# A decoder layer's MLP as three fp32r products of high and low parts, the weights split on ScalarE and VectorE

## The chip, the cores and the metric

The kernel runs on all 8 cores of one Trainium2 chip, one program, with no exchange between the cores. The metric is the device time in microseconds of the slowest core. The kernel before took 454.79 us, the median of 3 runs (454.39 to 455.24).

## The reference

One layer of a conditioned hybrid decoder (DEPTH = 1, D = 1024) for two groups of tokens that use the same weights: a prompt of 1024 positions, and 8 sequences of 8 new positions with cached keys and values. Everything is float32.

```
mod = silu(c) @ ada_w + ada_b                 # six pieces of 1024: shift, scale, gate, twice
x  = LN1(alpha*x + g1 * MIX(x*(1+s1)+b1))     # conv, pooling and forgetting attention, gated and merged
h2 = x*(1+s2) + b2
a, b = split(h2 @ w_gate_up)                  # 1024 -> 2 x 2816
f  = (silu(a) * b) @ w_down                   # 2816 -> 1024
x  = LN2(alpha*x + g2 * f)
```

Only the two matrix products of the MLP (w_gate_up, w_down) and the last twelfth of `mod` (part of the gate g2) are computed differently by the change.

## The kernel before

Each core has its own 128 prompt positions and one sample sequence of 8 new ones, N = 136 columns in all. Activations lie with channels on the partitions: h2 is [128, 8, 136], 8 tiles of 128 channels. Every core computes the keys and values of the whole prompt for itself, then queries, convolution, pooling, attention, gates, the branches, the output projection, the first layer norm, the MLP and the second layer norm. All of it is written by hand for each engine's queue, with semaphores; there is no planner. What an engine does next is the order of its own block of code.

**Weights.** SP loads the weights in chunks (`CHUNKS`, `LOADS_AT`), most of them 2 MB, into six slots of 16 KB per partition: E0, E1, L0, L1, L2, L3. The chunk that follows in a slot is issued when the semaphore `w_used`, which PE counts up at the end of each chunk, says that the one before it is done (`CHUNK_BEFORE`, L354). The last chunks are eleven pieces of gate-up weights `("gu", i)` (2 MB: 1024 rows, 256 columns of a and 256 of b) and eleven of down weights `("dn", i)` (1 MB: 256 rows, 1024 columns), and between them the last two pieces of the modulation weights, `("ada", 10)` and `("ada", 11)`. Gate-up piece 0 goes to E1, 1 to L0, modulation piece 11 to L1; then dn 0, gu 2, dn 1, gu 3, dn 2, gu 4, ... go round L2, L3, E0, E1, L0, L1. Gate-up piece 4 therefore follows modulation piece 11 in slot L1.

**The MLP on PE.** `first_hidden()` multiplies gate-up piece 0, tile after tile of h2 as they become ready; `hidden(i)` does the others: 4 tiles t of 128 output channels by 8 tiles k, 32 products of a 128×128 weight tile with 136 columns, into PSUM banks 4 to 7; `down(i)` does 8 by 2 = 16 products into banks 0 to 3, which collect over all pieces. The order is first_hidden, then hidden(i), down(i−1) for i = 1 to 10, then down(10). Float32 products are issued as two pairs of weight load and matmul each. ScalarE takes the silu of the a half (`sil`, L686) when `a_done` says that tiles 0 and 1 are there, VectorE multiplies it with the b half (`ff`, L993). A product of a chunk waits for the chunk itself (`taken`).

**The modulation.** Piece 10 is multiplied on PE (`ada`, L1032: 8 tiles by 4 groups, float32). Piece 11 belongs to `ADA_BY_DVE`: VectorE makes the weighted sums of its rows in 16 steps (`ada_sums`, L773 and L775) behind ff(0) and ff(1), and PE only adds up over the partitions (`ada_rows`, L1047, 16 matmuls) ahead of hidden(3). In both cases ScalarE copies the row out (`modrow_copy`), PE transposes it (`ada_t`), and VectorE adds the bias (`modulation`). PE waits for `modrow_copy(11)` ahead of tile 2 of hidden(3), since both use bank 7.

**The first layer norm.** VectorE adds the residual tile by tile (`residual`, L950 and L952) as tiles of the output projection come (wo 0, wo 1); PE takes the mean of tiles 0 to 3 (`mean`, L1336) ahead of the last tile of wo 1 and of tiles 4 to 7 behind it; VectorE centres, ScalarE squares and takes the root (`norm`), PE takes the variance (L1350), VectorE divides (`divide`, L969) and makes h2 (L983, L984). `zerow`×`ndr` products (L1363, L1415) clear banks.

The keys and values (L1083, L1163) are already computed in the way that the change brings to the MLP: operands are split into fp32r parts, high = the value rounded to fp32r, low = the value less the high part, and each product is the sum high×high + high×low + low×high. Their matmuls have 512 and 260 columns.

Of the kernel before, what the change touches and what calls it, by code (L numbers as in the profile page):

```python
# [25 lines left out]
P = 128  # L26
NCORES = 8
D = 1024
# [95 lines left out]
SUM_BEFORE = {6: 4, 7: 5, 9: 8, 11: 9}  # L124
# [20 lines left out]
def build(nc, a, out):  # L145
    with ExitStack() as ctx:
# [32 lines left out]
        cst = S("cst", [P, NCST])  # L179
        hown = S("hown", [P, KD, NX])  # L180
        o = S.off
# [5 lines left out]
        adasum[9] = adasum[11] = adasum[8]  # L187
        kown = S("kown", [P, HP, N])
        vnew = S("vnew", [DS, HALF])
        vlow = S("vlow", [DS, 2 * VF])  # L190
        modrow = S("modrow", [P, 2 * P])
# [61 lines left out]
        R = Region(r_h + KB16 + 4 * 5 * T + 4 * NP, 4 * 2 * NT * (CST + N))  # L253
        sil = [R(f"sil{i}", [P, 2, N]) for i in range(2)]
        ff = [R(f"ff{i}", [P, 2, N]) for i in range(2)]
# [16 lines left out]
        sq, h2, x1 = R("sq", [P, KD, N]), R("h2", [P, KD, N]), R("x1", [P, KD, N])  # L272
        rstd, sd = R("rstd", [P, N]), R("sd", [P, N])
        slot_at = [r_e, r_e + KB16, r_w2, r_h, r_k, r_k + KB16]
        slot = [Region(o, KB16)(f"slot{i}", [P, KB16 // 4]) for i, o in enumerate(slot_at)]

# [12 lines left out]
        def modcol(t, c):  # L289
# [13 lines left out]
            a_done sil_done ff_done dn_done r2_done y_done y2_done  # L303
# [7 lines left out]
        def chunk_view(c):  # L311
            kind = c[0]
            v = slot[SLOT[c]]
# [186 lines left out]
        def _(act):  # L500
# [165 lines left out]
            modrow_copy(9)  # L666
            act.wait_ge(s["xown_in"], 16)
# [30 lines left out]
        def _(dve):  # L698
# [271 lines left out]

            dve.wait_ge(s["ax_done"], 1)
# [4 lines left out]
            centre(0)  # L976
            dve.wait_ge(s["ab_done"], KD // 2 + 1)
# [40 lines left out]
        def _(pe):  # L1018
# [7 lines left out]
            def ada(j, tiles=range(KD)):  # L1026

                w = taken(("ada", j))
                pe.wait_ge(s["modrow_done"], mods_after(j) - 1)
                for k in tiles:  # L1030
                    for g in range(4):
                        m = mm(ps[32 * g:32 * g + 2, 6, 0:P], ct[:, k, :], w[:, k, g * P:(g + 1) * P], start=k == 0, stop=k == KD - 1)  # L1032
# [323 lines left out]
            def first_hidden():  # L1356

                w = taken(("gu", 0))
# [5 lines left out]
                for k in range(KD):  # L1364
                    pe.wait_ge(s["h2_done"], 2 * k + 2)
                    if k == KD // 2:
                        ada_t(10)
                    for t in range(4):
                        m = mm(ps[:, 4 + t // 2, (t % 2) * N:(t % 2 + 1) * N], w[:, k, t * P:(t + 1) * P], h2[:, k, :],  # L1369
                               start=False, stop=k == KD - 1 and t % 2 == 1)  # L1370
# [4 lines left out]
            def hidden(i):  # L1375
                free = [("ff_done", i - 1)] if i >= 2 else []
                w = taken(("gu", i))
                for t in range(4):
# [4 lines left out]
                    if i == 3 and t == 0:  # L1383
                        ada_rows(11)
# [6 lines left out]
                    for k in range(KD):  # L1391
                        m = mm(ps[:, b, (t % 2) * N:(t % 2 + 1) * N], w[:, k, t * P:(t + 1) * P], h2[:, k, :], start=k == 0, stop=k == KD - 1)  # L1392
# [4 lines left out]
            def down(i):  # L1397
                w = taken(("dn", i))
                pe.wait_ge(s["ff_done"], i + 1)
                for t in range(KD):  # L1400
                    if i == FFC - 1 and t == KD - 1:
                        mean("r2_done", range(4))
                    for k in range(2):
                        m = mm(ps[:, t // 2, (t % 2) * N:(t % 2 + 1) * N], w[:, k, t * P:(t + 1) * P], ff[i % 2][:, k, :],  # L1404
                               start=False, stop=i == FFC - 1 and t % 2 == 1 and k == 1)
# [141 lines left out]
```

## Time and profile before

The profiled execution took 455.73 us; the slowest core, core 6, has a span of 453.9 us from its first to its last instruction. The cores' spans lie between 440.6 and 453.9 us, their mean granted TensorE clock between 0.975 and 0.992 of 2.4 GHz. All rows are of core 6.

| part of the span of 453.9 us | PE | PE weight loads | VectorE | ScalarE | GpSimd |
|---|---|---|---|---|---|
| busy us | 424.9 | 392.2 | 207.2 | 88.2 | 43.9 |
| share | 94% | 86% | 46% | 19% | 10% |
| instructions | 3603 | 3603 | 389 | 187 | 70 |

| MLP | matmuls | busy us | mean ns |
|---|---|---|---|
| first_hidden, L1369 | 64 | 7.8 | 281 |
| hidden, L1392 | 640 | 75.9 | 279 |
| down, L1404 | 352 | 42.6 | 279 |

Busy time is the time in which at least one instruction of the group runs; matmuls overlap, so the mean of one is longer than the distance from one to the next. A line of the page names the source line, the engine, the operation, the tile written and the tiles read, and for PE the rows and columns of the stationary tile and the shape of the moving one.

### The profile page before, as it was taken

The page shows a single profiled execution, that of the slowest core. Times are in us where ns is not written, and L with a number is a line of the kernel's source. Part 1 is how long each engine was busy: PE and PEld are TensorE (multiplying, and loading weights), DVE is VectorE, ACT ScalarE, POOL GpSimd, SP SyncE. Part 2 cuts the span into 40 slices and gives each one's busy share as a digit, 9 for nine tenths or more (in the row PEclk, how much of TensorE's full clock was granted, in tenths as well). Part 3 has the DMA queues.
Part 4 walks back from the last instruction along what each step waited for, and adds up shares of the span by engine and source line. Part 5 has one row for each costly group of instructions (what it writes and reads, how often), then busy time and mean ns, then how long its engine had stood idle before and what let it go on. Part 6 is the DMA issues. An engine that isn't in the chain of part 4 may idle for free.

```text
span 453.9 us, 8272 instructions; the slowest of 8 cores (440.6 to 453.9 us)
## 1 busy us (share of the span) xinstructions
PE 424.9 (94%) x3603; PEld 392.2 (86%) x3603; DVE 207.2 (46%) x389; ACT 88.2 (19%) x187; POOL 43.9 (10%) x70
## 2 busy tenths in 40 slices
PE   7598999988999999999979999999999999999993
PEld 7265666988999999879969899998999999999992
DVE  0235449999954655585590552424770000000025
ACT  1122327430111612133010421003000000000004
POOL 0000004040001000443430000200400000000000
PEclk9698999998999999999997999999999999999999
DMA  6999992805675985906799989999750999996001
GB/s 129 258 249 305 284 325 77 280 1 185 241 264 153 332 294 212 335 28 227 252 333 332 341 256 322 352 336 367 277 225 25 342 334 328 349 401 264 1 0 49
DMA packets 21380, 109.68 MB, mean 242 GB/s; under 512 B 3832, under 2 KB 12736, under 8 KB 15072
## 3 DMA queue, kind: packets, MB, share of 16 engines
q1 hardware_dynamic: 19456, 102.78, 67.2%
q0 software_dynamic: 976, 4.85, 3.2%
q10 hardware_dynamic: 912, 1.53, 1.1%
q8 instruction: 28, 0.46, 0.4%
q14 instruction: 8, 0.07, 0.1%
HBM read 107.37 MB, written 1.75 MB: 240 GB/s over the span
## 4 chain that ended last, share of the span: by engine, by line
PE 74%; DMA 8%; DVE 7%; SPq 4%; ACT 3%; issue 2%; ACTq 1%; DVEq 0%
PE ps L1193 26%; PE ps L1392 16%; PE ps L1404 9%; PE ps L1163 8%; DMA hx<-in_x 8%; PE ps L1083 4%; SPq L366 3%; DVE adasum L775 2%; PE ps L1369 2%; PE ps L1245 2%; PE ps L1232 1%; DVE slot L775 1%; PE ps L1047 1%; PE ps L1336 1%; SPq L358 1%
## 5 line engine op out<-in xcount | busy, mean ns | idle before, releaser
L1193 PE MATMUL ps<-hown,slot 128*128 128x136 f32 (+2 forms) x704 | 87.3, 285 | 0.0
L1193 PEld LDWEIGHTS ps<-hown,slot 128*128 128x128 f32 x704 | 85.9, 194 | 0.7 <-issue 0.6
L1392 PE MATMUL ps<-h,slot 128*128 128x136 f32 x640 | 75.9, 279 | 0.0
L1392 PEld LDWEIGHTS ps<-h,slot 128*128 128x128 f32 x640 | 74.9, 190 | 0.2 <-issue 0.2
L993 DVE TENSOR_TENSOR ff<-ps,sil 128x272 f32<-128x272 f32 x11 | 4.9, 441 | 93.6 <-PE ps L1392 84.9
L1404 PE MATMUL ps<-ff,slot 128*128 128x136 f32 x352 | 42.6, 279 | 0.0
L1404 PEld LDWEIGHTS ps<-ff,slot 128*128 128x128 f32 x352 | 41.6, 190 | 0.0
L775 DVE SCALAR_TENSOR_TENSOR adasum<-slot,ct,adasum 128x512 f32<-128x512 f32 x49 | 40.8, 833 | 0.0
L1163 PE MATMUL ps<-wvhi,hhi 128*128 128x260 f32 x128 | 37.5, 293 | 0.0
L1163 PE MATMUL ps<-wvhi,hlo 128*128 128x260 f32 x128 | 36.8, 288 | 0.0
L1163 PE MATMUL ps<-wvlo,hhi 128*128 128x260 f32 x128 | 36.7, 286 | 0.0
L775 DVE SCALAR_TENSOR_TENSOR slot<-slot,ct 128x512 f32<-128x512 f32 x49 | 36.4, 743 | 0.0
L1083 PE MATMUL ps<-hhi,wkhi 128*128 128x512 f32 x64 | 21.5, 449 | 7.2 <-DVE hhi L736 6.8
L1163 PEld LDWEIGHTS ps<-wvhi,hhi 128*128 128x128 f32 x128 | 24.8, 194 | 0.9 <-issue 0.8
L1163 PEld LDWEIGHTS ps<-wvhi,hlo 128*128 128x128 f32 x128 | 24.8, 194 | 0.0
L1163 PEld LDWEIGHTS ps<-wvlo,hhi 128*128 128x128 f32 x128 | 24.7, 193 | 0.0
L686 ACT ACTIVATE sil<-ps 128x272 f32<-128x272 f32 x11 | 4.4, 398 | 100.8 <-PE ps L1392 93.3
L1083 PEld LDWEIGHTS ps<-hhi,wkhi 128*128 128x128 f32 x64 | 13.3, 214 | 11.5 <-issue 8.0
L1083 PE MATMUL ps<-hhi,wklo 128*128 128x512 f32 x64 | 21.0, 417 | 0.0
L1083 PE MATMUL ps<-hlo,wkhi 128*128 128x512 f32 x64 | 18.6, 396 | 0.6 <-DVE hlo L741 0.6
L429 POOL TENSOR_TENSOR wvlo<-wvraw,wvhi 128x2080 fp32r<-128x2080 f32 x2 | 10.1, 5044 | 86.8 <-ACT wvhi L538 86.8
L718 DVE TENSOR_TENSOR mod<-ps,vec 128x4 f32<-128x4 f32 x8 | 1.3, 162 | 32.5 <-PE ps L1078 32.5
(225 smaller groups left out, 545.4 us busy)
## 6 DMA issues: line engine op xcount, KB each, us to landing
slot<-in_gu SPq DMA_DIRECT2D x11, 2048.0 KB, 17.6
slot<-in_ada SPq DMA_DIRECT2D x8, 2048.0 KB, 14.3
slot<-in_g SPq DMA_DIRECT2D x6, 2048.0 KB, 10.5
slot<-in_dn SPq DMA_DIRECT2D x11, 1024.0 KB, 14.2
slot<-in_cv SPq DMA_DIRECT2D x3, 2048.0 KB, 10.8
slot<-in_br SPq DMA_DIRECT2D x3, 2048.0 KB, 10.0
hx<-in_x SPq DMA_DIRECT2D x8, 516.0 KB, 16.0
slab<-in_ada SPq DMA_DIRECT2D x4, 1024.0 KB, 16.5
```

The costliest lines, as they stand in the source:

```text
L358: sp.dma_start(slab[k // 2][:, :, cols], a["ada"][k // 2][:, :, cols]).then_inc(done, 16)
L366: sp.dma_start(wkraw[:, :, k, :], a["wk"][:, :, k, :].rearrange("i p n -> p i n")).then_inc(x_in[k], 16)
L429: G.tensor_tensor(lo, raw, hi.bitcast(F32), ALU.subtract).then_inc(s[done], 1)
L775: V.scalar_tensor_tensor(out=to, in0=w[:, k, :], scalar=ct[:, k, c:c + 1], in1=to, op0=ALU.mult, op1=ALU.add).then_inc(s["ada_sum"], 1)
L993: V.tensor_tensor(ff[i % 2][:, :, :], pair(5 + 2 * (i % 2), N), sil[i % 2][:, :, :], ALU.mult).then_inc(s["ff_done"], 1)
L1083: return mm(ps[:, n, :], w[:, p // 2, k, (p % 2) * P:(p % 2 + 1) * P], x[:, k, c * HALF:(c + 1) * HALF], start=start, stop=stop)
L1163: m = mm(ps[0:x.shape[2], at, 0:VF], x[:, k, :], w[:, k, :], start=k == 0 and n == 0, stop=k == KD - 1 and w is wvlo[i])
L1193: m = mm(o, w[:, k, t * P:(t + 1) * P], x[:, k, :], start=k == 0, stop=k == depth - 1)
L1245: m = mm(ps[ROWS[j], 6 + p % 2, 0:OWN], val[:, b, h * HD:(h + 1) * HD], pt[j][:, b, :], start=b == 0, stop=b == KD - 1)
L1369: m = mm(ps[:, 4 + t // 2, (t % 2) * N:(t % 2 + 1) * N], w[:, k, t * P:(t + 1) * P], h2[:, k, :], start=False, stop=k == KD - 1 and t % 2 ...
L1392: m = mm(ps[:, b, (t % 2) * N:(t % 2 + 1) * N], w[:, k, t * P:(t + 1) * P], h2[:, k, :], start=k == 0, stop=k == KD - 1)
L1404: m = mm(ps[:, t // 2, (t % 2) * N:(t % 2 + 1) * N], w[:, k, t * P:(t + 1) * P], ff[i % 2][:, k, :], start=False, stop=i == FFC - 1 and t ...
```

## The change

The MLP's products are written as three fp32r matmuls each. ScalarE copies the weights of every piece to fp32r (`guhi`, two buffers; `dnhi`, one buffer), VectorE subtracts that from the weights in place, in the slot (`slotlo`); h2 and ff are split in the same way. PE waits for the low parts instead of for the chunk. Modulation piece 11 leaves `ADA_BY_DVE`: its 16 steps on VectorE go, and `ada(11)` on PE takes the place of `ada_rows(11)`. `sil` and `ff` move to other memory. The order of the loads is as before.

```
-ADA_BY_DVE = (4, 5, 6, 7, 8, 9, 11)
+ADA_BY_DVE = (4, 5, 6, 7, 8, 9)
...
# ScalarE
+            def gate_up_high(i):
+                act.wait_ge(slot_in[SLOT["gu", i]], 16 * SLOT_TURN["gu", i])
+                if i >= 2:
+                    act.wait_ge(*used("gu", i - 2))
+                elif i:
+                    act.wait_ge(*used("br", 1))
+                else:
+                    act.wait_ge(s["ndr_done"], 3)
+                    act.wait_ge(s["out_lf"], 16)
+                for c in range(2):
+                    k = slice(4 * c, 4 * c + 4)
+                    A.copy(guhi[i % 2][:, k, :], chunk_view(("gu", i))[:, k, :]).then_inc(s["guhi_done"], 1)
+            def down_high(i):
+                act.wait_ge(slot_in[SLOT["dn", i]], 16 * SLOT_TURN["dn", i])
+                act.wait_ge(*(used("dn", i - 1) if i else used("br", 0)))
+                for c in range(2):
+                    A.copy(dnhi[:, c, :], chunk_view(("dn", i))[:, c, :]).then_inc(s["dnhi_done"], 1)
...
+            gate_up_high(0)
+            gate_up_high(1)
             norm(0)
+            for i in range(KD // 2):
+                act.wait_ge(s["h2_done"], 4 * i + 4)
+                A.copy(h2hi[:, 2 * i:2 * i + 2, :], h2[:, 2 * i:2 * i + 2, :]).then_inc(s["h2hi_done"], 1)
             modrow_copy(10)
             for i in range(FFC):
+                if i:
+                    down_high(i - 1)
                 if i == 3:
                     modrow_copy(11)
                 act.wait_ge(s["a_done"], i + 1)
                 if i >= 2:
                     act.wait_ge(s["ff_done"], i - 1)
                 A.activation(sil[i % 2][:, :, :], pair(4 + 2 * (i % 2), N), ACT.Silu).then_inc(s["sil_done"], 1)
+                if i + 2 < FFC:
+                    gate_up_high(i + 2)
+            down_high(FFC - 1)
# VectorE
+            def gate_up_low(i, c):
+                dve.wait_ge(s["guhi_done"], 2 * i + c + 1)
+                k = slice(4 * c, 4 * c + 4)
+                V.tensor_tensor(chunk_view(("gu", i), slotlo)[:, k, :], chunk_view(("gu", i))[:, k, :],
+                                guhi[i % 2][:, k, :].bitcast(F32), ALU.subtract).then_inc(s["gulo_done"], 1)
+            def down_low(i, c):
...
+            gate_up_low(0, 0)
+            gate_up_low(0, 1)
             dve.wait_ge(s["ax_done"], 1)
             for k in range(KD):
+                if k in (2, 4):
+                    gate_up_low(1, k // 2 - 1)
                 dve.wait_ge(*(used("wo", k // 4) if k // 2 % 2 else (s["wo_done"], k // 4 + 1)))
                 residual(k, pair(k // 2, N)[:, k % 2, :], G1, ax, "r_done")
...
+                if k % 2:
+                    h2_low(k // 2)
             modulation(10)
             for i in range(FFC):
+                for c in range(2 if i else 0):
+                    down_low(i - 1, c)
                 if i == 5:
                     modulation(11)
...
                 V.tensor_tensor(ff[i % 2][:, :, :], pair(5 + 2 * (i % 2), N), sil[i % 2][:, :, :], ALU.mult).then_inc(s["ff_done"], 1)
-                if i < 2:
-                    ada_sums(11, range(KD * i, KD * i + KD))
+                dve.wait_ge(s["ff_done"], i + 1)
+                V.tensor_copy(ffhi[i % 2][:, :, :], ff[i % 2][:, :, :]).then_inc(s["ffhi_done"], 1)
+                dve.wait_ge(s["ffhi_done"], i + 1)
+                V.tensor_tensor(fflo[i % 2][:, :, :], ff[i % 2][:, :, :], ffhi[i % 2][:, :, :].bitcast(F32),
+                                ALU.subtract).then_inc(s["fflo_done"], 1)
+                for c in range(2 if i + 2 < FFC else 0):
+                    gate_up_low(i + 2, c)
+            for c in range(2):
+                down_low(FFC - 1, c)
# PE
             def first_hidden():
-                w = taken(("gu", 0))
+                w = guhi[0], guhi[0], chunk_view(("gu", 0), slotlo)
+                pe.wait_ge(s["gulo_done"], 2)
...
-                    pe.wait_ge(s["h2_done"], 2 * k + 2)
+                    pe.wait_ge(s["h2lo_done"], k // 2 + 1)
...
             def hidden(i):
-                w = taken(("gu", i))
+                w = guhi[i % 2], guhi[i % 2], chunk_view(("gu", i), slotlo)
+                pe.wait_ge(s["gulo_done"], 2 * i + 2)
...
                     if i == 3 and t == 0:
-                        ada_rows(11)
+                        ada(11)
...
-                        m = mm(ps[:, b, (t % 2) * N:(t % 2 + 1) * N], w[:, k, t * P:(t + 1) * P], h2[:, k, :], start=k == 0, stop=k == KD - 1)
+                        for n, x in enumerate((h2hi, h2lo, h2hi)):
+                            m = mm(ps[:, b, (t % 2) * N:(t % 2 + 1) * N], w[n][:, k, t * P:(t + 1) * P], x[:, k, :],
+                                   start=k == 0 and n == 0, stop=k == KD - 1 and n == 2)
...
             def down(i):
-                w = taken(("dn", i))
-                pe.wait_ge(s["ff_done"], i + 1)
+                w = dnhi, dnhi, chunk_view(("dn", i), slotlo)
+                pe.wait_ge(s["dnlo_done"], 2 * i + 2)
+                pe.wait_ge(s["fflo_done"], i + 1)
...
+                        for n, x in enumerate((ffhi, fflo, ffhi)):
+                            m = mm(ps[:, t // 2, (t % 2) * N:(t % 2 + 1) * N], w[n][:, k, t * P:(t + 1) * P], x[i % 2][:, k, :],
+                                   start=False, stop=i == FFC - 1 and t % 2 == 1 and k == 1 and n == 2)
```

## Rows read from the trace of the kernel before

**Rows 1.** The page: granted clock by slice; the chain's shares by line.

```profile
PEclk9698999998999999999997999999999999999999
...
PE ps L1193 26%; PE ps L1392 16%; PE ps L1404 9%; PE ps L1163 8%; DMA hx<-in_x 8%; PE ps L1083 4%; SPq L366 3%; DVE adasum L775 2%; PE ps L1369 2%; PE ps L1245 2%; PE ps L1232 1%; DVE slot L775 1%; PE ps L1047 1%; PE ps L1336 1%; SPq L358 1%
```

**Rows 2.** The chain of waits in order of time: start, duration (us), what.

```profile
318.14 4.02 PE ps L1369 x32
...
325.98 7.41 PE ps L1392 x64
333.39 3.71 PE ps L1404 x32
...
348.22 0.55 PE ps L1047 x16
...
434.33 6.95 PE ps L1404 x60
```

**Rows 3.** Groups by line and shape: busy us, mean ns | idle before.

```profile
L1392 PE MATMUL ps<-h,slot 128*128 128x136 f32 x640 | 75.9, 279 | 0.0
...
L741 DVE TENSOR_TENSOR hlo<-hx,hhi 128x1032 fp32r<-128x1032 f32 x8 | 9.8, 1225 | 0.0
...
L538 ACT CAST wvhi<-wvraw 128x2080 fp32r<-128x2080 f32 x2 | 3.9, 1931 | 4.8 <-DMA wvraw<-in_wv 4.8
```

**Rows 4.** One line's instructions, ns min/median/max: fp32r load and matmul, then the transposes' load.

```profile
L1221 PEld LDWEIGHTS ps<-trir,identr x8: 187/188/188, 168.4 to 206.4; 128*128 128x128 f32 x8
L1221 PE MATMUL ps<-trir,identr x8: 220/220/223, 168.7 to 206.6; 128*128 128x128 f32 x8
...
L1232 PEld LDWEIGHTS ps<-cst,prob x64: 137/140/143, 185.9 to 217.6; 128*128 128x128 f32 x64
```

**Rows 5.** Timeline, loads and matmuls of two columns: start us, us, what.

```profile
67.71 0.64 PEld L1078 LDWEIGHTS ps<-selc,modrow 128*128 128x128 f32 x4
...
67.93 0.50 PE L1078 MATMUL ps<-selc,modrow 128*128 128x2 f32 x4
```

**Rows 6.** Timeline of PE after an idle stretch, value products.

```profile
103.69 0.40 PE L1047 MATMUL ps<-adasum,rowsel 128*2 128x128 f32 x8 [3.56 <-DVE slot L775]
...
104.78 0.42 PE L1163 MATMUL ps<-wvhi,hlo 128*128 128x260 f32 x1
105.00 0.42 PE L1163 MATMUL ps<-wvlo,hhi 128*128 128x260 f32 x1
```

**Rows 7.** Stretches: length, PE busy, granted clock, DMA share, GB/s.

```profile
104.00:107.40 3.40, 3.40 (x26) 0.50 0.59 145
...
340.00:348.00 8.00, 8.00 (x71) 1.00 0.01 2
```

**Rows 8.** Timeline of SP's queue: issue of gate-up pieces 0 and 1.

```profile
276.25 0.33 SPq L354 DMA_DIRECT2D slot<-in_gu  x1
...
287.65 0.33 SPq L354 DMA_DIRECT2D slot<-in_gu  x1
```

**Rows 9.** Issue to landing of gate-up pieces 0, 1 and 4, one answer each.

```profile
DMA to landing us min/median/max: 20.8/20.8/20.8
...
DMA to landing us min/median/max: 22.4/22.4/22.4
...
DMA to landing us min/median/max: 10.5/10.5/10.5
```

**Rows 10.** Timeline of the first normalisation: VectorE, then PE.

```profile
298.85 0.35 DVE L950 SCALAR_TENSOR_TENSOR r<-ps,mod,ax 128x128 f32<-128x128 f32 x1 [2.86 <-PE ps L1193]
...
317.06 0.44 DVE L969 TENSOR_TENSOR r<-r,rstd 128x272 f32<-128x272 f32 x1
...
322.38 0.35 DVE L984 TENSOR_SCALAR h<-r,lnA,lnB 128x8 f32<-128x8 f32 x1
...
307.85 1.09 PE L1336 MATMUL ps<-r,meanw 128*128 128x136 f32 x8
...
312.18 1.06 PE L1032 MATMUL ps<-slot,ct 128*2 128x128 f32 x32
```

More of the change, by code:

```diff
@@ L179, in build @@
         cst = S("cst", [P, NCST])
+        o = S.off
         hown = S("hown", [P, KD, NX])
+        h2hi = Region(o, 4 * KD * NX)("h2hi", [P, KD, N], F32R)
         o = S.off
@@ L186, in build @@
         adasum[8] = Region(r_w1 + WVSZ - 4 * HALF, 4 * HALF)("adasum8", [P, HALF])
-        adasum[9] = adasum[11] = adasum[8]
+        adasum[9] = adasum[8]
+        o = S.off
         kown = S("kown", [P, HP, N])
@@ L190, in build @@
         vlow = S("vlow", [DS, 2 * VF])
+        R = Region(o, S.off - o)
+        sil = [R(f"sil{i}", [P, 2, N]) for i in range(2)]
+        ff, fflo = [], []
+        for i in range(2):
+            o = R.off
+            ff.append(R(f"ff{i}", [P, 2, N]))
+            fflo.append(Region(o, 4 * 2 * N)(f"fflo{i}", [P, 2, N], F32R))
         modrow = S("modrow", [P, 2 * P])
@@ L252, in build @@
         sels = R("sels", [P, HP, SG // DS, DS], F32R)
-        R = Region(r_h + KB16 + 4 * 5 * T + 4 * NP, 4 * 2 * NT * (CST + N))
-        sil = [R(f"sil{i}", [P, 2, N]) for i in range(2)]
-        ff = [R(f"ff{i}", [P, 2, N]) for i in range(2)]
+        R = Region(r_h + KB16 + 4 * T, 2 * HSZ - KB16 - 4 * T)
+        ffhi = [R(f"ffhi{i}", [P, 2, N], F32R) for i in range(2)]
+        guhi = [R(f"guhi{i}", [P, KD, HALF], F32R) for i in range(2)]
+        dnhi = R("dnhi", [P, 2, D], F32R)
         R = Region(r_w1, KB16)
@@ L271, in build @@
         R = Region(r_w1, KB16)
-        sq, h2, x1 = R("sq", [P, KD, N]), R("h2", [P, KD, N]), R("x1", [P, KD, N])
+        sq = R("sq", [P, KD, N])
+        o = R.off
+        h2 = R("h2", [P, KD, N])
+        h2lo = Region(o, 4 * KD * N)("h2lo", [P, KD, N], F32R)
+        x1 = R("x1", [P, KD, N])
         rstd, sd = R("rstd", [P, N]), R("sd", [P, N])
@@ L275, in build @@
         slot = [Region(o, KB16)(f"slot{i}", [P, KB16 // 4]) for i, o in enumerate(slot_at)]
+        slotlo = [Region(o, KB16)(f"slotlo{i}", [P, KB16 // 4], F32R) for i, o in enumerate(slot_at)]
         ps = ctx.enter_context(nc.psum_tensor("ps", [P, 8, 512], F32))
@@ L309, in build, with chunk_view @@
         wv_in = [s["wv0_in"], s["wv1_in"]]
-        def chunk_view(c):
+        def chunk_view(c, of=slot):
             kind = c[0]
-            v = slot[SLOT[c]]
+            v = of[SLOT[c]]
             if kind == "br":
@@ L969, in divide @@
                 V.tensor_tensor(x, x, rstd[:, None, :].to_broadcast([P, 2, N]), ALU.mult).then_inc(s["d_done"], 1)
+            def gate_up_low(i, c):
[4 more added lines that the diff above has]
+            def down_low(i, c):
+                dve.wait_ge(s["dnhi_done"], 2 * i + c + 1)
+                V.tensor_tensor(chunk_view(("dn", i), slotlo)[:, c, :], chunk_view(("dn", i))[:, c, :],
+                                dnhi[:, c, :].bitcast(F32), ALU.subtract).then_inc(s["dnlo_done"], 1)
+            gate_up_low(0, 0)
+            gate_up_low(0, 1)
             dve.wait_ge(s["ax_done"], 1)
             for k in range(KD):
+                if k in (2, 4):
+                    gate_up_low(1, k // 2 - 1)
                 dve.wait_ge(*(used("wo", k // 4) if k // 2 % 2 else (s["wo_done"], k // 4 + 1)))
@@ L976, in _, with h2_low @@
             centre(0)
+            def h2_low(i):
+                dve.wait_ge(s["h2hi_done"], i + 1)
+                x = slice(2 * i, 2 * i + 2)
+                V.tensor_tensor(h2lo[:, x, :], h2[:, x, :], h2hi[:, x, :].bitcast(F32), ALU.subtract).then_inc(s["h2lo_done"], 1)
             dve.wait_ge(s["ab_done"], KD // 2 + 1)
@@ L1031, in ada @@
                     for g in range(4):
-                        m = mm(ps[32 * g:32 * g + 2, 6, 0:P], ct[:, k, :], w[:, k, g * P:(g + 1) * P], start=k == 0, stop=k == KD - 1)
+                        m = mm(ps[32 * g:32 * g + 2, b, cols], ct[:, k, :], w[:, k, g * P:(g + 1) * P], start=k == 0, stop=k == KD - 1)
                 if KD - 1 in tiles:
@@ L1368, in first_hidden @@
                     for t in range(4):
-                        m = mm(ps[:, 4 + t // 2, (t % 2) * N:(t % 2 + 1) * N], w[:, k, t * P:(t + 1) * P], h2[:, k, :],
-                               start=False, stop=k == KD - 1 and t % 2 == 1)
+                        for n, x in enumerate((h2hi, h2lo, h2hi)):
+                            m = mm(ps[:, 4 + t // 2, (t % 2) * N:(t % 2 + 1) * N], w[n][:, k, t * P:(t + 1) * P], x[:, k, :],
+                                   start=False, stop=k == KD - 1 and t % 2 == 1 and n == 2)
                         if k == KD - 1 and t == 1:
@@ L1391, in hidden @@
                     for k in range(KD):
-                        m = mm(ps[:, b, (t % 2) * N:(t % 2 + 1) * N], w[:, k, t * P:(t + 1) * P], h2[:, k, :], start=k == 0, stop=k == KD - 1)
+                        for n, x in enumerate((h2hi, h2lo, h2hi)):
+                            m = mm(ps[:, b, (t % 2) * N:(t % 2 + 1) * N], w[n][:, k, t * P:(t + 1) * P], x[:, k, :],
+                                   start=k == 0 and n == 0, stop=k == KD - 1 and n == 2)
                     if t == 1:
```

7 lines of the change are left out of this document (3 added, 4 removed).

## The prediction

> **What bounds the kernel now.** First the page: PE is busy at full clock in nearly every slice, and the lines of the MLP hold 27% of the chain that ended last (16% gate-up, 9% down, 2% the first piece) [rows 1]. Then the chain in order of time: from 318.14 us to the normalisation at the end it stays on PE, piece after piece with nothing between: a gate-up piece takes 7.41 us, a down piece 3.71 us (the last two, stripped of their last tile, 6.95 us), and beside those only 0.55 us for piece 11 of the modulation [rows 2]. So this stretch costs what PE issues. Then the groups: a 136-column float32 product is two matmul instructions; 7.41 us for 64 are 0.116 us each, 0.232 a product [rows 2, 3]. Their mean of 279 ns is latency, overlapped. VectorE and ScalarE have next to nothing to do there, and DMA stood still from 340 to 348 us [rows 7].
>
> **The products.** Each of the 11×(32+16) = 528 products becomes three fp32r matmuls, 1584 in all; before 528×0.232 = 122.5 us. The trace has no fp32r matmul of 136 columns between loads of 128, so I take it apart. Streaming: if float32's two passes over 136 columns take the 116 ns of their spacing, 163 of their 279 ns are latency [rows 3]; one pass over 128 columns would then last 163+55 = 218 ns and two passes 272. The eight fp32r matmuls of 128 columns last 220 [rows 4]: one pass. 136 columns stream in about 58 ns (half of 116). Loading: every matmul has its own weight load, repeated even where the stationary tile is the same as the one before. Loads of 128 columns for fp32r last 187 to 188 ns, while those of the transposes last 140 [rows 4]. How often such loads follow one another is seen where only two columns stream: four matmuls take 0.50 us together, 0.163 of it latency, so they end (0.50−0.163)/3 = 0.11 us apart; their four loads give (0.64−0.19)/3 = 0.15, the first one being early [rows 5]. Bounds: 58 ns (streaming alone) and 0.15. I take 0.110, the row with the same load and the shortest stream. 1584×0.110 = 174.2 us, **+51.7 us**. A gate-up piece becomes 96×0.11 = 10.6 us, a down piece 5.3.
>
> The rule that speaks against this: the load that lasts 140 ns shows that 128 columns can be loaded in less than half the time that I assume, and the fp32r rows at 188 say that it isn't so for them [rows 4]. The Trainium skill (TensorE: Matmul & The Clock Gate, Weight-path perf modes) has a fast weight load that is on for 128 weights of any type but FP32; if fp32r counted as such, the stream would bound the product and rival B hold. The same page (Back-to-back issue gap) gives 81 ns per load and matmul at 128 columns; by it the products would cost 1584×0.081 = 128.3 us, +5.8 instead of +51.7, which is an estimate and rival E.
>
> **What the splits cost beside PE.** For one MLP piece ScalarE copies 2×2048 and 2×1024 elements: 2080 took 1931 ns [rows 3], so 1.9+1.9+0.95+0.95 = 5.7 us, with the silu about 6.1. VectorE subtracts as many; 1032 took 1225 ns [rows 3], so at most 2.4+2.4+1.2+1.2 = 7.2 us, with ff, its high and low part under 8.5. PE's 15.8 us per piece hide both, so I price them at nothing there; were PE at 58 ns (8.4 us a piece), VectorE would be level with it. The loads need 3 MB per 15.8 us, less than before. SP's queue keeps its order; gate-up piece 2 is issued when the output projection's slot is free, some 8 us later by (1) below, and lands long before its turn. Taking the 16 VectorE steps of modulation piece 11 away saves nothing: they lay beside PE.
>
> **Where they are not hidden.** Four places, each from the order of the queues.
> (1) VectorE's `gate_up_low(0, ·)` and `gate_up_low(1, ·)` stand ahead of and inside the first residual. Piece 0 lands at 276.25+20.8 = 297.05 us, piece 1 at 287.65+22.4 = 310.05 [rows 8, 9]. Residuals 0 and 1 came at 298.85 [rows 10]; now they wait for two copies and a subtraction (303.5), which costs nothing yet. But residual 2 stands behind `gate_up_low(1, 0)`: landing 310.05, copy 1.9, subtract 2.3, 314.3. Residuals 2 and 3 end at 315.1; PE's mean of tiles 0 to 3, at 307.85 before [rows 10], waits for them, and the last tile of the output projection (1.9 us) behind it, perhaps at half clock after 6.4 us idle. Meanwhile `gate_up_low(1, 1)` runs to 317.3. Residuals 6 and 7 follow the late tile and end at 319 to 320 instead of 311.7: **+8.0** (bounds 4, if the landing comes early, and 10).
> (2) The first gate-up piece used to start at 318.14, one tile behind the division at 317.06 [rows 10]. Now it wants two tiles, ScalarE's high copy and VectorE's low part: 0.9+0.5+0.45 = **+1.9** (1 to 3).
> (3) `modrow_copy(10)` moves behind the four high copies on ScalarE, and PE's `ada_t(10)` at k = 4 waits for it. VectorE's h2 chain ended at 322.7 [rows 10]; four times a wait of 0.5 and a subtraction of 0.45 put it near 326.5, where PE would be ready at 325.2: **+1.3** (0 to 3).
> (4) Modulation piece 11 takes 64 matmuls on PE; 32 of piece 10 took 1.06 [rows 10], so 2.1 instead of 0.55: +1.6. The large thing is behind it. Gate-up piece 4 goes into the slot of that piece, so it is issued only when `ada(11)` ends. Before, the issue at 348.8 landed 10.5 us later [rows 2, 9] and PE needed it 11.3 us later (7.41+3.71 and a little): just in time. Now ScalarE's order is `gate_up_high(4)`, `down_high(2)`, `modrow_copy(11)`, and PE's hidden(3) stops at its third tile for that last copy. From the end of `ada(11)`: landing 10.5, two copies 3.9, down's two 2.0, modrow 0.3 = 16.7; PE fills 5.3 of it with the first two tiles. A stall of **11.4 us**. VectorE's low parts are done a little later than that, under cover of tiles 2 and 3. After 3.6 us idle the value products ran at half clock for the 3.4 us of one stretch, 0.22 apart [rows 6, 7]; here this costs **+1.7**. (Bounds for the stall: 8 with a faster landing, 16 with a slow one.)
> (5) The last down piece: there is one `dnhi`, so ScalarE starts on it only when down(9) ends: copies 2×0.95, the subtraction of the second half 1.2, signals 0.2, **+3.3** (2 to 6), with nothing to do for PE. For the other pieces a whole gate-up piece (10.6 us) hides this.
>
> **Sum**, against the profiled execution (455.73 us; span 453.9): 51.7+8.0+1.9+1.3+1.6+11.4+1.7+3.3 = 80.9, so 536.6. The median shown is 0.94 lower; the prediction is **536 us**, slower. Its own range is 520 to 556: (1) to (5) can be 10 to 13 less or some 8 more, and PE's spacing 0.107 to 0.117 (−5 to +11).
>
> **Rivals.**
> B, the stream sets the pace: the loads of fp32r hide like those of the transposes, and a matmul takes 58 ns: 91.9 us, −30.6. The waits remain, the one at hidden(3) longer (16.7−2.8 = 13.9): 8.0+1.9+1.3+1.6+13.9+1.7+3.3 = 31.7. Time 456.8, and below before as soon as the waits together are under 30.6 us; that is the point that decides, and I know them to ±8. For it: one pass in the 220 ns. Against: 188 ns of load, not 140. Chance 8%, half of it not slower; times 445 to 470.
> C, the clock: the array streams only half the time, and if the grant falls to 1.2 GHz for the whole MLP, loads and stream double; at that clock 0.22 apart [rows 6]: 1584×0.217 = 344, +221 instead of +51.7, 706 us. Against: the low clock stands in the trace only behind idle PE. 3%.
> D, load and stream add up, 0.11+0.058 = 0.168: 266 us, +143.6, 628 us. Against: at the low clock 260 columns stream in 217 ns and the matmuls start 0.22 apart, loads included [rows 6]. 3%.
> E, loads partly pulled ahead, halfway between 58 and 110: 0.084, 133 us, +10.6, 496 us. Nothing in the rows shows such a spacing between loads of 188 ns. 4%.
> The forecast has 82%. Its range joined with E's gives 496 to 560 for 8 times in 10; B, C and D are outside. A difference under 0.2% (0.9 us) can't be told from none here. Faster 0.03, same 0.02, slower 0.95.
>
> **What would show it.** Gate-up lines: 3×32 matmuls per piece, starting 0.11 apart, in 10.6 us. 60 ns would be B, 0.17 D, a PEclk of 5 throughout C. VectorE's residual 2 waiting for a copy of gate-up piece 1 around 312 us; PE idle some 11 us in the middle of hidden(3), released by the copy of modrow; about 3 us idle ahead of the last down piece, released by VectorE. ScalarE and VectorE busy for 40 to 55% of a piece. If PE stops elsewhere between pieces, I have misread the order of the copies.

## The result: 692 us, half of it at 1.2 GHz

The changed kernel takes 691.91 us (median of 10 runs, 690.57 to 720.59) against 455.01 for the kernel before, measured beside it: a ratio of 1.524, interval 1.518 to 1.529. The forecast was 536 us with a range of 496 to 560, so the sign was right and the size was not. What happened comes closest to rival C, which was priced at 706 us and given 3%. The first four experiments below ran on a chip where the one run of the kernel before took 473.86 us, and their traces show granted clocks of 0.81 ahead of the MLP, so they are read by their stretches.

All eight cores show it: their spans lie between 675.7 and 689.9 us, their mean granted clocks between 0.728 and 0.739 (0.975 to 0.992 before). The profiled execution took 691.7 us. The page of its slowest core, core 7, busy times, granted clock by slice, then groups (busy us, mean ns | idle before):

```profile
PE 641.9 (93%) x4179; PEld 608.5 (88%) x4179; DVE 282.1 (41%) x443; ACT 152.2 (22%) x235; POOL 42.9 (6%) x70
...
PEclk9999998999999999997555556555555555555557
...
L1476 PE MATMUL ps<-h2hi,guhi 128*128 128x136 f32 x320 | 131.0, 409 | 9.8 <-ACT modrow L537 9.8
...
L1476 PEld LDWEIGHTS ps<-h2hi,guhi 128*128 128x128 f32 x320 | 104.5, 327 | 10.3 <-issue 10.3
...
L1491 PE MATMUL ps<-ffhi,dnhi 128*128 128x136 f32 x176 | 73.2, 416 | 3.6 <-DVE slotlo L1026 3.6
```

PE is as busy as before (93%, 94% before), so its busy share doesn't tell the two kernels apart. The row of the clock does: 5, 1.2 of 2.4 GHz, through nearly the whole MLP, where before it was 9 ([rows 1]). A matmul lasts 409 ns and its load 327.

The chain of waits of core 7 in order of time (start, duration, what):

```profile
285.94 21.39 DMA slot<-in_gu
...
307.35 1.91 ACT guhi L694
...
309.27 2.29 DVE slotlo L1020
...
312.01 1.27 PE ps L1416 x4
...
326.01 9.86 PE ps L1451 x48
...
346.23 20.48 PE ps L1476 x96
366.71 10.24 PE ps L1491 x48
...
407.67 3.57 PE ps L1112 x64
...
411.26 9.76 DMA slot<-in_gu
...
426.63 0.17 ACT modrow L537
...
426.94 10.48 PE ps L1476 x48
...
663.99 2.37 DVE slotlo L1026 x2
```

Read against [rows 2]: a gate-up piece takes 20.48 us where it took 7.41, a down piece 10.24 where it took 3.71; between the pieces the chain has the waits that the prediction named, and no others. The spans differ by 689.9−453.9 = 236.0 us:

| part | before | after | difference | forecast |
|---|---|---|---|---|
| the MLP's matmuls | 122.5 | 333.4 | +210.9 | +51.7 and 1.7 |
| start of the first piece | 318.14 | 326.01 | +7.9 | 8.0+1.9 |
| modulation piece 11 on PE | 0.55 | 3.57 | +3.0 | +1.6 |
| PE idle in hidden(3) | 0 | 9.8 | +9.8 | +11.4 |
| wait ahead of the last down piece | 0 | 3.6 | +3.6 | +3.3 |

122.5 is 528×0.232. 333.4 is the sum over the chain: 20.0 for the first piece, 9×20.48+5.9+10.48 for the others, 10×10.24+10.3 for down. The rows add to 235.2.

The timeline of PE where the first piece starts shows the moment of the fall:

```profile
326.01 0.33 PE L1451 MATMUL ps<-h2hi,guhi 128*128 128x136 f32 x1 [2.64 <-DVE h2lo L1043]
...
326.51 0.28 PE L1451 MATMUL ps<-h2lo,guhi 128*128 128x136 f32 x1
326.63 0.28 PE L1451 MATMUL ps<-h2hi,slotlo 128*128 128x136 f32 x1
326.73 0.39 PE L1451 MATMUL ps<-h2hi,guhi 128*128 128x136 f32 x1
326.91 0.42 PE L1451 MATMUL ps<-h2lo,guhi 128*128 128x136 f32 x1
327.13 0.41 PE L1451 MATMUL ps<-h2hi,slotlo 128*128 128x136 f32 x1
```

The first products start 0.11 us apart, as forecast (0.110); then, 0.7 us into the piece, 0.21. PE had been idle for 2.64 us just ahead, waiting for `h2lo`. Stretches of the same core (start:end, length, PE busy with the number of matmuls, granted clock, DMA share, GB/s), and then one of core 6 of the kernel before:

```profile
330.00:405.00 75.00, 75.00 (x354) 0.50 0.12 43
406.00:412.00 6.00, 6.00 (x76) 0.50 0.00 0
412.10:417.00 4.90, 4.90 (x45) 1.00 0.75 261
419.00:662.00 243.00, 235.06 (x1103) 0.50 0.23 87
```

```profile
326.00:434.00 108.00, 108.00 (x944) 1.00 0.69 244
```

PE works without a pause for 75 us at 1.2 GHz and isn't given more. The clock comes back only behind the 64 float32 matmuls of modulation piece 11 (407.6 to 411.2). Behind the pause of 9.8 us in hidden(3) it is low again and stays low for 235 us of work. Before, a busy PE had 1.00 all through the MLP. The Trainium skill (TensorE: Matmul & The Clock Gate, Why this matters for your kernels) advises to keep TensorE busy continuously, without long gaps, for the highest throughput. The trace disagrees for this stream: from 330 to 405 us it has no gap and a granted clock of 0.50, and the measurement decides.

### The profile page after: what moved, and what is told of

The parts are those of the page before. It is cut to its first block, busy times and chain, and to the rows that moved or that the text cites. A ratio compares the mean times of both kernels' runs of the same rounds, so it can differ in the third digit from the quotient of the medians.

```text
span 689.9 us, 9545 instructions; the slowest of 8 cores (675.7 to 689.9 us)
## 1 busy us (share of the span) xinstructions
PE 641.9 (93%) x4179; PEld 608.5 (88%) x4179; DVE 282.1 (41%) x443; ACT 152.2 (22%) x235; POOL 42.9 (6%) x70
## 4 chain that ended last, share of the span: by engine, by line
PE 79%; DMA 8%; DVE 6%; SPq 4%; ACT 3%; issue 1%; DVEq 0%; ACTq 0%
PE ps L1476 28%; PE ps L1491 16%; PE ps L1273 15%; PE ps L1243 5%; DMA slot<-in_gu 5%; PE ps L1163 3%; DMA hx<-in_x 3%; PE ps L1451 3%; SPq L382 2%; DVE slot L820 1%; PE ps L1325 1%; PE ps L1312 1%; PE ps L1416 1%; DVE adasum L820 1%; PE ps L1127 1%
## 5 line engine op out<-in xcount | busy, mean ns | idle before, releaser
L1476 PE MATMUL ps<-h2hi,guhi 128*128 128x136 f32 x320 | 131.0, 409 | 9.8 <-ACT modrow L537 9.8
L1476 PE MATMUL ps<-h2lo,guhi 128*128 128x136 f32 x320 | 130.7, 409 | 0.0
L1476 PE MATMUL ps<-h2hi,slotlo 128*128 128x136 f32 x320 | 130.7, 408 | 0.0
L1476 PEld LDWEIGHTS ps<-h2hi,guhi 128*128 128x128 f32 x320 | 104.5, 327 | 10.3 <-issue 10.3
L1476 PEld LDWEIGHTS ps<-h2lo,guhi 128*128 128x128 f32 x320 | 104.5, 327 | 0.0
L1476 PEld LDWEIGHTS ps<-h2hi,slotlo 128*128 128x128 f32 x320 | 104.5, 326 | 0.0
L1491 PE MATMUL ps<-ffhi,dnhi 128*128 128x136 f32 x176 | 73.2, 416 | 3.6 <-DVE slotlo L1026 3.6
L1491 PE MATMUL ps<-fflo,dnhi 128*128 128x136 f32 x176 | 73.0, 415 | 0.0
L1491 PE MATMUL ps<-ffhi,slotlo 128*128 128x136 f32 x176 | 72.9, 414 | 0.0
L1491 PEld LDWEIGHTS ps<-ffhi,dnhi 128*128 128x128 f32 x176 | 58.6, 333 | 3.8 <-DVE slotlo L1026 3.8
L1026 DVE TENSOR_TENSOR slotlo<-slot,dnhi 128x1024 fp32r<-128x1024 f32 x22 | 25.9, 1220 | 54.4 <-ACT dnhi L700 54.4
```

Source lines behind the costliest of these rows:

```text
L1026: V.tensor_tensor(chunk_view(("dn", i), slotlo)[:, c, :], chunk_view(("dn", i))[:, c, :], dnhi[:, c, :].bitcast(F32), ALU.subtract).then_i ...
L1476: m = mm(ps[:, b, (t % 2) * N:(t % 2 + 1) * N], w[n][:, k, t * P:(t + 1) * P], x[:, k, :], start=k == 0 and n == 0, stop=k == KD - 1 and n ...
L1491: m = mm(ps[:, t // 2, (t % 2) * N:(t % 2 + 1) * N], w[n][:, k, t * P:(t + 1) * P], x[i % 2][:, k, :], start=False, stop=i == FFC - 1 and ...
```

## The experiments

Four questions: is it the fp32r stream or the pauses; which property of the stream; what ends the low stretch; and what is left with the clock kept. In all windows below the columns are those of the last fence.

**e_fp32: the same waits, another stream.** The splits and all their waits stay, but PE issues one float32 product of the high parts in place of three (the low parts are left out of the sum).

```
# first_hidden, hidden; down in the same way
-for n, x in enumerate((h2hi, h2lo, h2hi)):
-    m = mm(ps[...], w[n][:, k, t * P:(t + 1) * P], x[:, k, :], ...)
+m = mm(ps[...], w[0][:, k, t * P:(t + 1) * P].bitcast(F32), h2hi[:, k, :].bitcast(F32), ...)
```

> The changed kernel with all its splits, copies and waits, but PE issues one float32 product (from the high parts read as float32) where it had three fp32r ones; the low parts are left out of the result. Stream theory (the clock stays at 1.2 GHz because an fp32r matmul of 136 columns streams for only half the time that its load takes): float32 fills the stream, so PE runs at 2.4 GHz in the MLP, 0.116 us from matmul to matmul, and the time is 455.7 plus my five hand-off terms without the products, about 488 us (range 478 to 498). Gap theory (an idle PE drops the clock and in this kernel, with ScalarE and VectorE at work beside it, it doesn't come back): low clock from the first MLP piece on, 0.227 apart, about 600 us.

Measured: 489.75 us. Core 5:

```profile
367.00:371.00 4.00, 0.00 (x0) 1.00 0.95 401
371.10:381.00 9.90, 3.84 (x17) 0.50 1.00 379
382.00:466.00 84.00, 82.52 (x712) 1.00 0.57 201
```

The pause in hidden(3) is there (10.6 us, ended by the modulation row's copy), and so are the 2.6 us ahead of the first piece and 3.57 us ahead of the last. In the long pause the granted clock is 1.00 up to 371 us, then 0.50 until some 4 us of work are done, and from 382 us on it is 1.00 again for 84 us. So with this stream a wait costs its own length and a few microseconds of low clock behind it, not the rest of the MLP. The kernel takes 202 us less than the changed one, with the same splits on ScalarE and VectorE beside PE.

**e_wide: more to stream behind each load.** Each of the three matmuls moves 272 columns, both halves of a pair of tiles, in place of 136 (so it adds up other sums than the kernel's, at the same loads and waits).

```
-ps[:, b, (t % 2) * N:(t % 2 + 1) * N], w[n][...], x[:, k, :]
+ps[:, b, 0:2 * N], w[n][...], x[:, 2 * (k // 2):2 * (k // 2) + 2, :]
```

> The changed kernel with the same 1584 matmuls and weight loads, each streaming 272 columns (two tiles of the activations side by side) instead of 136; the result is not the MLP's. Stream theory: one pass over 272 columns takes 113 ns at 2.4 GHz, longer than the load, so the clock stays up, 0.12 us from one to the next: 455.7 - 122.5 + 190 + 29 = 552 us, 140 less than with half the columns. Gap theory, or a theory that fp32r matmuls as such are held at 1.2 GHz: 0.227 to 0.24 apart, 715 to 735 us, more than the changed kernel.

Measured: 568.2 us (565.3 to 569.0), core 1:

```profile
405.00:540.00 135.00, 134.91 (x1076) 1.00 0.35 125
```

Twice the streamed columns, same loads and waits, and the kernel is 124 us faster than the changed one: the matmuls start 0.125 us apart (1076 in 134.9 us), full clock. Had the clock been down whatever is streamed, it would have been over 700 by the estimate above.

**e_load64: less to load.** In nearly all of the matmuls only 64 of the 128 stationary columns are loaded and multiplied; half of the output channels are left out.

```
+c = P if (k, n) in ((0, 0), (KD - 1, 2)) else 64
-m = mm(ps[:, b, ...], w[n][:, k, t * P:(t + 1) * P], x[:, k, :], ...)
+m = mm(ps[0:c, b, ...], w[n][:, k, t * P:t * P + c], x[:, k, :], ...)
```

> The changed kernel with weight loads of 64 columns instead of 128 in nearly all of the 1584 matmuls (one or two of 24 per tile stay full), so half of the output channels are left out; 136 columns stream as before. Stream theory: load 53 ns, stream 57 ns, the stream fills the time again: 2.4 GHz and about 0.060 apart, 455.7 - 122.5 + 97 + 33 = about 463 us, if ScalarE and VectorE keep up (8.5 us of VectorE per piece of 8.6). Gap theory or fp32r as such: 0.113 to 0.12 apart at 1.2 GHz, about 550 us.

Measured: 487.7 us (486.0 to 488.6). The chain of core 0 in the middle of the MLP, and a stretch:

```profile
415.14 6.58 PE ps L1478 x96
421.72 3.04 PE ps L1494 x48
```

```profile
415.00:460.00 45.00, 45.00 (x675) 1.00 0.61 229
```

That is 0.068 and 0.063 us a matmul with 136 columns moving: the load of 128 columns, not the stream, makes the 0.112 of the changed kernel at full clock. The 25 us beyond the expected 463 are in part this spacing (some 106 us for the 1584 matmuls, where 97 were expected) and in part waits of PE for VectorE's queue that the slower kernel doesn't have, as rival B had it for a fast PE; they aren't worked out to the end. Both changes, more columns moved and fewer loaded, brought the full clock back, with the long pause still there. In the changed kernel the 136 columns stream for some 57 of the 112 ns of a step (half of float32's 116 [rows 3]), and both changes raise that share. Which property of the stream keeps the clock down isn't shown by itself. The Trainium skill (TensorE: Matmul & The Clock Gate, LDWEIGHTS) has the load's time grow with the columns loaded; by its formula 128 take 107 ns, an estimate. The 0.112 us for 128 agree with that; the 0.068 us for 64 don't test it, as the stream of 57 ns is nearly as long.

**e_order: is it the one long pause?** The splits of gate-up pieces 1 and 4 move behind h2 and behind the modulation row's copy, so that the pause in hidden(3) goes.

```
+            gate_up_high(1)          # ScalarE: behind modrow_copy(10), was ahead of norm(0)
...
+                    gate_up_high(4)  # behind modrow_copy(11), was behind silu(2)
...
+            for c in range(2):       # VectorE: behind modulation(10)
+                gate_up_low(1, c)
...
```

> The changed kernel with two splits moved in the queues, nothing left out: those of gate-up piece 1 behind the first layer norm and h2, those of gate-up piece 4 behind the copy of the modulation row of piece 11. That takes away the idle PE before the last tile of the output projection (5.3 us) and most of that in the middle of hidden(3) (9.8 us). Stream theory: the clock falls in the first MLP piece all the same and stays down; only the waits go: 692 - 15 = 677 us (670 to 683). Gap theory: the clock has no reason to fall, 0.11 apart: about 515 us.

Measured: 668.6 us (667.7 to 671.6), and neither theory holds. The pause of some 2.5 us ahead of the first piece is still there, and all eight cores run at 0.50 from it to modulation piece 11. Behind that piece six of them kept 2.4 GHz up to the wait of 3.6 us ahead of the last down piece (spans 551.3 to 571.4 us); cores 4 and 7 fell and stayed low (665.8 and 651.8). In the two other runs cores 0 and 4, and cores 0, 4 and 6, were the long ones. Core 4 is shown:

```profile
410.00:422.00 12.00, 12.00 (x110) 1.00 1.00 329
424.00:540.00 116.00, 116.00 (x546) 0.50 0.34 127
```

The same stream runs 12 us at 1.00 and then, behind a pause of 0.81 us at 422.4 for a late low part, 116 us at 0.50. The stream alone doesn't force the low clock, and a long pause isn't needed. That gave a third theory: this stream keeps whichever clock it finds. Full clock survived pauses of 0.61 us (core 0), of 0.48 and 0.55 us (core 2) and of 0.59 us (core 7); it fell behind 0.81 (core 4) and behind 0.75 (core 7). The four cores that had no pause there didn't fall.

**e_burst: does a dense stretch lift it?** e_order with 24 float32 products of 128 columns put in ahead of hidden(5) and of hidden(8).

```
+if i in (5, 8) and t == 0:
+    for _ in range(24):
+        mm(ps[:, b, 0:P], meanw[:, :], meanw[:, :], start=True, stop=True)
```

> The reordered kernel of before (e_order) with 24 float32 products of 128 columns, whose result is overwritten, ahead of hidden(5) and of hidden(8). In e_order six cores of eight ran the fp32r pieces at 2.4 GHz from modulation piece 11 on, the two others fell back after a pause of 0.8 us and stayed at 1.2. Hold theory (this stream keeps the clock that it finds: at 2.4 GHz as long as PE doesn't pause, at 1.2 GHz it never gets it back; only a full stream lifts it): from the first burst on every core is at 2.4 GHz, 0.112 apart; the slowest at 575 to 590 us, the bursts' 10.6 us included. Stream theory as I had it (the half-filled stream itself pulls the clock down): down again behind each burst, about 680 us on the cores that fell.

Measured: 581.0 us, one run. Core 5, the slowest:

```profile
433.00:446.00 13.00, 13.00 (x63) 0.50 0.50 191
447.00:550.00 103.00, 103.00 (x925) 1.00 0.30 107
```

It had fallen behind a pause of 0.66 us. Behind the 24 extra products (442.6 to 449.9) the clock is back, and the same fp32r stream holds 1.00 for the 48 us to the second burst and for 48 us behind it. The run takes 88 us less than e_order, for 12.6 us of work that computes nothing; it is one run, and which cores fall differs from run to run.

**e_gate_only: fp32r in gate-up alone.** Down products are one float32 product of high parts; the low part of down is left out.

> The changed kernel with gate-up in three fp32r products and down in one float32 product from the high part (the low part is left out of the result), all splits and waits kept. Hold theory: the clock is down in the first piece (PE waited for h2), the first down piece, a full stream, lifts it, and the gate-up pieces behind it keep it: 455.7 + 352*(0.336-0.232) + 32 = about 524 us, some 15 more if a down piece is too short to lift it and modulation piece 11 has to. Stream theory: each gate-up piece falls back to 1.2 GHz: 352*(0.64-0.232) = +144 and the waits, about 620 us.

Measured: 550.07 and 579.26 us, two runs; the first is read. Core 6:

```profile
331.00:374.00 43.00, 43.00 (x203) 0.50 0.19 70
375.00:400.00 25.00, 23.02 (x251) 1.00 0.21 73
402.00:422.00 20.00, 13.63 (x63) 0.50 0.58 231
423.00:520.00 97.00, 97.00 (x864) 1.00 0.42 164
```

Low through gate-up pieces 0 and 1, up in the first float32 down piece (5.82 us long), held through fp32r gate-up, down again in the pause of hidden(3), up in a down piece. The time is over my 524 (up to 15 more) because the low stretches are longer than I took: gate-up pieces 0 and 1 take 40.6 us for 21.4 at full clock, the rest of hidden(3) 10.48 for 5.4, and the two down pieces behind them 11.3 for 7.5, some 28 us in all.

**b_first32, b_first2: take the pauses out.** Both drop the causes of long pauses: modulation piece 11 loaded and multiplied in hidden(2), a second buffer for the last down piece's high part, and float32 for gate-up piece 0 (b_first32) or 0 and 1 (b_first2), so that PE doesn't wait for their splits.

```
-("gu", 0), ("gu", 1), ("dn", 0), ("gu", 2), ("dn", 1), ("ada", 11)]
+("gu", 0), ("gu", 1), ("dn", 0), ("ada", 11), ("gu", 2), ("dn", 1)]
...
+dnhi10 = Region(...)("dnhi10", [P, 2, D], F32R)     # in guhi[1]
...
```

> The changed kernel arranged so that PE never pauses in the MLP: gate-up piece 0 in float32 as before the change (no split of it, and h2 is split behind the first piece), the split of piece 1 behind h2, modulation piece 11 on PE in the middle of hidden(2) so that gate-up piece 4 comes in time, its row copied behind silu(2), and a second buffer for the high part of the last down piece. Hold theory: the float32 piece keeps the clock up, the fp32r stream behind it has no pause and holds 2.4 GHz: 455 + 496*(0.336-0.232) = 51.6 + 2 to 5 for modulation and the switch, 505 to 515 us. Stream theory: 1.2 GHz in the fp32r part, 455 + 496*(0.64-0.232) = about 660 us.

> As b_first32, with gate-up pieces 0 and 1 in float32, so that the split of h2 and of piece 2 lies beside them and PE has no pause of 3.6 us ahead of hidden(1). Hold theory: the clock never falls in the MLP on any core, the 1488 fp32r matmuls lie 0.112 apart, and what is left over the kernel before is 496-32 = 464 products by 0.336-0.232 us = 48.3 us and about 2 for modulation piece 11: 503 to 508 us. If the fp32r stream pulls the clock down by itself after some tens of microseconds, low stretches appear with no pause before them: 520 to 650 us.

Measured: b_first32 532.6 us, ratio 1.163 (1.155 to 1.171); b_first2 514.5 us, ratio 1.126 (1.108 to 1.143). b_first32 on core 5:

```profile
329.00:371.00 42.00, 42.00 (x212) 0.50 0.14 56
372.00:515.00 143.00, 143.00 (x1306) 1.00 0.45 163
```

A pause of 3.6 us is left ahead of hidden(1); all cores fall there for 41 to 44 us, until modulation piece 11, and then hold 1.00 for the rest; the 505 to 515 expected left that fall out. b_first2 was expected at 503 to 508, and is over that too: it has a pause of 1.45 us left (1.83 on core 2), ahead of down(0). There three of eight cores fell, for some 20 us, and five didn't, core 2 among them. Core 5, the slowest:

```profile
336.00:354.00 18.00, 18.00 (x97) 0.50 0.07 22
```

**b_pause and e_pause32: one pause, two streams.** Two copies on ScalarE behind the silu of hidden(6), for which PE waits ahead of tile 2, in b_first2 and in the kernel before.

```
+if i == 6:                                            # ScalarE
+    link(A.copy(merged[:, :, :], merged[:, :, :]))
+    A.copy(merged[:, :, :], merged[:, :, :]).then_inc(s["paused"], 1)
...
+if i == 6 and t == 2:                                 # PE
+    pe.wait_ge(s["paused"], 1)
```

> b_first2 with one pause: ahead of the third tile of hidden(6) PE waits for two extra copies of 128x1088 on ScalarE behind silu(6), 2.6 us; nothing else changed. Hold theory: the clock falls there and stays down to the end of the MLP: 48+4*96+6*48 = 720 matmuls by 0.101 us more = +73, and 2.6: about 581 us. If the fall behind the layer norm in the changed kernel had some other cause than the pause (the splits beside it, the change from float32), the clock comes back within one or two stretches: +2.6+2 = about 511 us.

> The kernel before, all float32, with the same pause of 2.6 us in hidden(6). Hold theory: a full stream lifts the clock again, one low stretch of 3.4 to 6.8 us at most: 455 + 2.6 + 1.7 to 3.4 = 459 to 461 us. Rival (any pause of this length costs the rest of the MLP at low clock): 455 + 2.6 + 240 matmul products of 0.22 = about 510 us.

Measured: 584.95 us and 458.27 us, one run each (before 455.17). b_pause, chain of core 0:

```profile
408.16 5.37 PE ps L1491 x48
...
414.98 1.11 ACT merged L735
...
416.22 10.48 PE ps L1491 x48
426.70 10.24 PE ps L1507 x48
```

and its stretches:

```profile
387.00:413.00 26.00, 26.00 (x235) 1.00 0.65 239
416.00:550.00 134.00, 133.78 (x627) 0.50 0.15 56
```

Half a piece takes 5.37 us ahead of the pause (2.69 us) and 10.48 behind it, on all eight cores, for 157 us to the end of the MLP. In the float32 kernel the same two copies dropped only cores 2 and 3, for one stretch of 3.4 us; core 2:

```profile
387.90:391.30 3.40, 3.40 (x17) 0.50 0.97 301
392.00:440.00 48.00, 48.00 (x417) 1.00 0.47 174
```

A pause of 2.69 us costs about 3 us with float32 products (one run; the kernel before spreads over 6 us) and 70 with the fp32r stream (584.95 against b_first2's 514.5). This is the cleanest pair. What still differs between its two kernels is the splits on ScalarE and VectorE; e_fp32 has these too and its clock came back. The pause of 1.45 us ahead of down(0), which dropped three cores in b_first2, is in b_pause as well and dropped none of eight there.

**b_nopause: the clock kept.** b_first2 with the split of down piece 0 ahead of the loop.

```
+            down_high(0)                 # ScalarE, ahead of the loop
...
-                if i:
+                if i > 1:
                     down_high(i - 1)
...                                        # VectorE's low parts in the same way
```

> b_first2 with the split of down piece 0 ahead of the piece loop on ScalarE and VectorE. In b_first2 PE paused 1.45 us ahead of down(0) for it; five cores kept 2.4 GHz there, three fell for 20.5 us, until modulation piece 11. Hold theory: without that pause no core shows 1.2 GHz between the layer norms; 455 + 464*0.104 + 2 = 503 to 506 us, all eight cores alike. If low stretches remain, something other than a pause brings them.

Measured: 504.02 us (497.5 to 507.8), ratio 1.097 (1.091 to 1.103). No core has a low clock in the MLP; their spans still lie between 491.2 and 506.0 us, so not all alike as expected. Core 3, with the busy us of PE, its loads, VectorE, ScalarE and GpSimd ahead of the clock:

```profile
320.00:490.00 170.00, 169.23 (x1557) 168.65 (x1556) 86.40 (x100) 62.24 (x57) 4.90 (x8) 1.00 0.47 175
```

and its group:

```profile
L1489 PE MATMUL ps<-h2lo,guhi 128*128 128x136 f32 x288 | 79.5, 276 | 0.0
```

276 ns a matmul in place of 409. The chain has 10.72 us for 96 and 5.36 for 48, 0.1117 apart. Of the 528 products 464 are fp32r: 1392×0.1117−464×0.232 = +47.8 us (1392 matmuls, not the 1488 of the text for b_first2), and the kernel is 504.02−456.34 = 47.7 above the one before; with runs from 497.5 to 507.8 us so close a match is partly chance. With clock and hand-offs mended, three loads of 0.112, 0.336 us, still stand against 0.232 for a float32 product. No version here beats the kernel before.

**e_ada11: the modulation piece alone.** The kernel before with `ada(11)` on PE in place of VectorE's sums.

```
-ADA_BY_DVE = (4, 5, 6, 7, 8, 9, 11)
+ADA_BY_DVE = (4, 5, 6, 7, 8, 9)
...
-                        ada_rows(11)
+                        ada(11)
```

> The kernel before with the second part of the change alone: modulation piece 11 multiplied on PE, its 16 steps on VectorE gone. By my sum +1.6 us (64 matmuls of 2.1 us for 0.55), and in the float32 kernel gate-up piece 4, issued 1.6 us later behind it, is then late by about the same: piece 4 was needed 11.3 us after the issue and landed after 10.5, so nothing more. +1.6 (1 to 3), ratio 1.003 to 1.006. Rival: VectorE's steps in slot L1 slowed nothing and PE's 64 narrow matmuls overlap better than 2.1 us: no difference.

Measured: 458.68 us (12 runs) against 456.97 (17), ratio 1.0008 (0.9976 to 1.0040): the expected 1.6 us lie within that interval, and so does nothing at all. Inconclusive.

## Why the prediction missed

**The step that failed** is "The products", with the end of (4): 1584 matmuls were priced at the 0.110 us of full clock, and the recovery from a pause at one stretch, +1.7 us. The spacing was right where the clock was (0.112). But it was 0.213 in nearly all of the MLP: 333.4 us in place of 174.2. By the measured spacing this splits into 1584×0.1117 = 176.9 us, +54.4 over before (forecast +51.7), and 156.5 us for the clock (forecast 1.7).

**Why it failed.** I took the recovery from the value products, which were back after 3.4 us [rows 6, 7]. Those move 260 columns behind a load; by the 58 ns of 136 columns these stream for 111 ns at full clock, nearly the 120 ns from one to the next in the same trace. The product that I had priced myself moves 136 in 58 of 110 ns. Rival C named just that, and I set it aside with "the low clock stands in the trace only behind idle PE". That was no argument: terms (1), (2) and (4) of the same sum put idle PE ahead of and into the fp32r stream, and nothing in the trace showed that such a stream comes back. The two facts together should have made C one of the likely cases. What C had wrong is that the stream by itself brings the clock down: b_nopause holds 2.4 GHz through 141 us of it behind modulation piece 11 (349 to 490 us). That its 706 came near 692 shows that it had the price of the low clock right, not what brings it.

**The rest, by its steps.** (1)+(2): 7.9 for 9.9; landing 307.3 (310.05 forecast), copy 1.91, subtraction 2.29 and residual 2 behind it came in the order forecast; the mean of the tiles waited 5.3 us and the last output tile ran at half clock, 3.51 us. (3): no stall of its own is seen, but the first piece took 20.0 us in place of 10.6, so the term wasn't tested. (4): PE idle 9.8 us for 11.4, released by the copy of the modulation row, as forecast; piece 11 itself 3.57 us, as it ran at half clock; 1.86 in b_nopause. (5): 3.6 for 3.3. "Splits beside PE at nothing" held at half clock, and at full clock too where they keep their order: in b_nopause the pieces follow one another without a wait. B and D fell by the 0.112 of b_nopause; E too. The "less than half the time" for the load of 140 ns doesn't follow from its rows, as 140 is three quarters of 188. With the clock kept, these terms would give 455.7+54.4+7.9+1.3+9.8+3.6 = 532.7, an estimate, near the forecast; so nearly all of the miss is the clock.

## What stays open

Pauses of 2.6 us and more dropped every core that had them in this fp32r stream. Shorter ones sometimes did and sometimes didn't: 0.66, 0.75, 0.81 and 1.06 dropped one core each, while 0.48 to 0.61 and 0.79 didn't (e_order, e_burst), nor 1.83 (core 2 of b_first2); 1.45 us dropped three of the seven cores that had it in b_first2 and none of eight in b_pause. So the length alone doesn't decide below 2 us, and no run tells what does. In the float32 stream 2.69 us dropped two of eight cores. A form with fewer loads, one for the two products that share a stationary tile, was not tried.

## What to carry over

Price a split product by its weight loads: three 128-column loads of 0.112 us each cost more than a float32 product of 136 columns (0.232). With more columns moved it can turn: if the float32 product grows with its columns, from some 200 on (0.336/0.232×136, an estimate that no run here tests). If what remains is a stream that is paced by its loads, as here, ask for both clocks: whether PE pauses ahead of it, and what dense work, if any, comes behind to lift the clock; until that is answered the low clock is a main case and not a tail. And read the clock's row per core before the busy shares: PE was 93% busy at 1.2 GHz and 94% at 2.4.

## What the runs showed of the hardware that I had not expected

In this stream the clock keeps the level that it finds: fp32r matmuls of 136 columns behind 128-column loads ran for 141 us at 1.00 (b_nopause) and for 235 us at 0.50 (the changed kernel), both without a change of their own. Behind a pause of 2.6 to 3.6 us it was low; behind 3 to 7 us of float32 matmuls it was high. Within one launch the cores differ: of eight running the same program, two took 652 and 666 us and six 551 to 571 (e_order). And a load for fp32r at 128 columns costs 0.112 us at 2.4 GHz and 0.213 at 1.2, where it sets the pace in both.
